# Attention masks applied as minima on VectorE in all four query chunks, with value products issued two key blocks at a time

**Profile.** The page is one execution under the profiler, slowest core; times in us unless marked ns, Lnnn a source line. Parts: engine busy times, 40 slices in busy tenths (PEclk is TensorE's granted clock), DMA queues, the critical chain, the costliest instruction groups (busy, mean ns, idle before and its releaser), DMA issues.

```text
span 1212.5 us, 19732 instructions; the slowest of 8 cores (1197.6 to 1212.5 us)
## 1 busy us (share of the span) xinstructions
PE 1128.2 (93%) x6037; PEld 481.3 (40%) x6037; DVE 622.4 (51%) x1166; ACT 551.9 (46%) x984; POOL 321.2 (26%) x798
## 2 busy tenths in 40 slices
PE   4998978899988999898999889999999999999996
PEld 2443433233332333333444344444444444444442
DVE  1467757664796612566656786842421432233233
ACT  1467768776899666766210433640131023103200
POOL 6367556540354200000006764510000000000000
PEclk9999989999999899999999999999999999999998
DMA  9627699574488162401648666781252144224011
GB/s 136 103 54 88 88 136 136 112 124 102 89 140 140 69 227 87 88 1 27 182 161 259 219 237 238 256 304 48 75 204 104 70 139 141 104 70 149 26 35 52
DMA packets 33349, 152.10 MB, mean 125 GB/s; under 512 B 4960, under 2 KB 5216, under 8 KB 26976
## 3 DMA queue, kind: packets, MB, share of 16 engines
q1 hardware_dynamic: 26352, 115.57, 28.1%
q0 software_dynamic: 6896, 35.28, 21.2%
HBM read 152.55 MB, written 54.53 MB: 171 GB/s over the span
## 4 chain that ended last, share of the span: by engine, by line
PE 82%; DMA 5%; issue 4%; ACT 4%; DVE 3%; POOL 2%; DVEq 0%; ACTq 0%; POOLq 0%; SPq 0%
PE psum L821 40%; PE psum L987 18%; PE psum L924 5%; PE psum L961 5%; PE psum L883 4%; PE psum L910 4%; PE psum L901 3%; PE psum L872 2%; ACT ptile L1061 1%; DMA w_gs<-w_g 1%; DMA xT<-x_t 1%; DMA sgr<-g_scr 1%; ACT rtmp L1030 1%; DMA g_scr<-sgs 1%; DMA w_cv<-w_cv 1%
## 5 line engine op out<-in xcount | busy, mean ns | idle before, releaser
L821 PE MATMUL psum<-mT,wup 128*128 128x512 bf16 x1024 | 224.8, 380 | 3.1 <-ACT mT L1105 2.3
L987 PE MATMUL psum<-w_dn,upT 128*128 128x512 bf16 x1024 | 221.7, 379 | 0.0
L1061 ACT ACTIVATE ptile<-psum 128x512 bf16<-128x512 f32 (+3 forms) x320 | 145.9, 538 | 48.5 <-PE psum L910 25.4
L821 PEld LDWEIGHTS psum<-mT,wup 128*128 128x128 bf16 x1024 | 100.0, 98 | 123.0 <-issue 5.2
L987 PEld LDWEIGHTS psum<-w_dn,upT 128*128 128x128 bf16 x1024 | 100.2, 98 | 120.8
L1114 ACT ACTIVATE rt<-psum 128x512 bf16<-128x512 f32 x128 | 75.7, 596 | 155.4 <-PE psum L821 153.0
L1275 DVE TENSOR_SCALAR_CACHE_REDUCE junk<-score,tk 128x512 bf16<-128x512 f32 (+6 forms) x70 | 107.9, 1541 | 47.4 <-POOL tk L1465 23.9
L821 PE MATMUL psum<-xT,w_gs 128*128 128x512 bf16 x512 | 122.6, 383 | 7.9 <-DMA w_gs<-w_g 5.8
L1424 POOL TENSOR_SCALAR mv<-mv 128x1 f32<-128x1 f32 (+1 forms) x36 | 12.2, 339 | 416.8 <-DVE mv L1141 412.1
L1396 DVE TENSOR_TENSOR upT<-rt 128x512 bf16<-128x512 bf16 x128 | 56.6, 449 | 125.4 <-ACT rt L1114 123.6
L1126 ACT ACTIVATE nn<-xr,mv 128x1024 f32<-128x1024 f32 x16 | 19.8, 1240 | 182.9 <-DVE mv L1145 182.9
(11 more groups left out here) (116 smaller groups left out, 1400.2 us busy)
## 6 DMA issues: line engine op xcount, KB each, us to landing
wup<-w_up_b SPq DMA_DIRECT2D x32, 1024.0 KB, 5.0
g_scr<-sgs SPq DMA_DIRECT2D x32, 512.0 KB, 4.9
sgr<-g_scr SPq DMA_DIRECT2D x32, 512.0 KB, 5.2
w_up_b<-w_up POOLq DMA_DIRECT2D x16, 512.0 KB, 10.0
w_dn_b<-w_down POOLq DMA_DIRECT2D x16, 512.0 KB, 8.4
w_dn<-w_dn_b SPq DMA_DIRECT2D x8, 1024.0 KB, 9.3
xr<-x SPq DMA_DIRECT2D x16, 512.0 KB, 4.9
h_scr<-nn SPq DMA_DIRECT2D x16, 512.0 KB, 3.7
```

The lines of the kernel that those rows point to most:

```text
L821: i = nc.tensor.matmul(p, w(c), x[:, c, :], start=(c == 0), stop=(c == n - 1))
L987: i = nc.tensor.matmul(b.f32, k.upT[f][:, t * 128:(t + 1) * 128], k.w_dn[f // 4][:, f % 4, half * 512:(half + 1) * 512], start=(f == 0), s ...
L1061: nc.scalar.activation(out=k.ptile[:, a % 4, g, 0:n], in_=ps.of(u + (g,)).f32[:, 0:n], func=AF.Exp, scale=0.125).then_inc(*done.on(("exp", ...
```

**Old kernel.**

| | before |
|---|---|
| median of the runs | 1206.31 us |
| profiled execution, its own time | 1213.52 us |
| its span on the slowest core (4) | 1212.5 us |
| TensorE busy | 1128.2 us (93%) |
| VectorE busy | 622.4 us (51%) |
| ScalarE busy | 551.9 us (46%) |
| GpSimd busy | 321.2 us (26%) |
| exponentials on ScalarE (L1061), 320 | 145.9 us, mean 538 ns |

**Computes.**

```python
logits = jnp.einsum("bqhd,bsd->bqhs", qib, ki)
score = jnp.einsum("bqh,bqhs->bqs", wib, jax.nn.relu(logits)) * idx_scale
score = jnp.where(causal[None], score, -jnp.inf)
_, sel = lax.top_k(score, k_sel)            # k_sel = 256
valid = sel <= t[None, :, None]
kg, vg = gather(k, sel), gather(v, sel)
att = jnp.einsum("bqgrd,bqkgd->bqgrk", qg, kg) * attn_scale
att = jnp.where(valid[:, :, None, None, :], att, -jnp.inf)
o = jnp.einsum("bqgrk,bqkgd->bqgrd", jax.nn.softmax(att), vg)
```

**Change tried.**

- The mask of all chunks is now 0 or 3e38, and VectorE applies it as a minimum on `ptile` for each `sc` unit; the identity matmuls that added it are gone.
- `pv` units take two key blocks (GROUP = 2): eight matmuls issued together, one completion event. The ring of `ptile` has eight slots instead of four.
- PSUM banks are shared anew: scores in banks 0 to 3, index logits in 0 to 4, attention accumulators in 4, 6 and 7, the index accumulator in 5, all else anywhere.
- The scheduler's table has shorter TensorE times for the units concerned, 0.1 us at each change of matmul shape ("rows": K of 64; "columns": 64 output partitions; "whole"), and a bonus of 20 ranks on TensorE for a unit of the current shape.

```diff
 NEG = -1.0e30
-MASKNEG = -30000.0
 KEEP = 3.0e38
...
-CLIPPED = (3,)
+RING = 8
+GROUP = 2
...
-    return [(kind, m, hp, j) for m in ms for hp in range(4) for j in range(4 * m + 4)]
+    return [(kind, m, hp, j) for m in ms for hp in range(4) for j in range(0, 4 * m + 4, GROUP if kind == "pv" else 1)]
...
+def pv_before(m, hp, j):
+    x = before(AT, AT_AT[m, hp, j], RING)
+    return ("pv",) + (x[:2] + (x[2] // GROUP * GROUP,) if len(x) > 1 else x)
...
     for hp in range(4):
-        for j in range(4 * m + 4):
-            units += [("sc", m, hp, j), ("pv", m, hp, j)]
+        for j0 in range(0, 4 * m + 4, GROUP):
+            units += [("sc", m, hp, j) for j in range(j0, j0 + GROUP)] + [("pv", m, hp, j0)]
         units += [("dn", m, hp), ("ym", m, hp)]
...
         n, m = ix_cols(i, kc), i // 4
-        part("pe", 1.5 * mm(n), [("any", ("kit", kc)), ("any", ("qi", hh, m)), ("pe", ("ixb",) + before(IX, IX_AT[i, kc, 2 * hh + 1], RELUS))], take=[("ixl", i, kc, 2 * hh), ("ixl", i, kc, 2 * hh + 1)])
+        part("pe", mm(n) + 0.02, [("any", ("kit", kc)), ("any", ("qi", hh, m)), ("pe", ("ixb",) + before(IX, IX_AT[i, kc, 2 * hh + 1], RELUS))], take=[("ixl", i, kc, 2 * hh), ("ixl", i, kc, 2 * hh + 1)])
     elif kind == "rl":
...
         m, nb = i // 4, min(8, i + 1 - j0)
-        free = all_on("pe", at_all("sc", [m - 2])) if m > 1 else []
+        free = all_on("dve", at_all("sc", [m - 2])) if m > 1 else []
         part("pe", nb * 0.06, [("dve", ("mask", i))] + free, take=[u])
...
         n = at_cols(m, j)
-        after = [("any", ("q", hp, m)), ("any", ("k", j // 4)), ("dve", ("const",)), ("pe", ("pv",) + before(AT, AT_AT[m, hp, j], 4))]
+        after = [("any", ("q", hp, m)), ("any", ("k", j // 4)), ("pe", pv_before(m, hp, j))]
         masked = [("any", ("mk", i, j0)) for i in range(max(2, 4 * m), 4 * m + 4) for j0 in range(0, i + 1, 8)]
-        if m in CLIPPED:
-            part("dve", 0.2 + n / 960, [("act", u)] + masked)
-        else:
-            after += masked
-        part("pe", (1.5 if m in CLIPPED else 3.5) * mm(n), after, take=[u + (0,), u + (1,)])
-        part("act", 2 * act_us(n), [("pe", u), ("pe", ("pv",) + before(AT, AT_AT[m, hp, j], 4))], frees=[u + (0,), u + (1,)])
+        part("dve", 0.2 + n / 960, [("act", u), ("dve", ("const",))] + masked)
+        part("pe", mm(n) + 0.02, after, take=[u + (0,), u + (1,)])
+        part("act", 2 * act_us(n), [("pe", u), ("pe", pv_before(m, hp, j))], frees=[u + (0,), u + (1,)])
     elif kind == "pv":
         _, m, hp, j = u
-        after = [("dve" if m in CLIPPED else "act", ("sc", m, hp, j)), ("any", ("v", j // 4))]
+        after = [("dve", ("sc", m, hp, x)) for x in range(j, j + GROUP)] + [("any", ("v", x // 4)) for x in range(j, j + GROUP)]
         if j > 0:
-            after.append(("pe", ("pv", m, hp, j - 1)))
-        part("pe", 2.2 * mm(at_cols(m, j)), after, take=[("acc", m, hp, 0), ("acc", m, hp, 1)] if j == 0 else [])
+            after.append(("pe", ("pv", m, hp, j - GROUP)))
+        part("pe", sum(2 * mm(at_cols(m, x)) + 0.02 for x in range(j, j + GROUP)), after, take=[("acc", m, hp, 0), ("acc", m, hp, 1)] if j == 0 else [])
     elif kind == "dn":
...
         n = 4 * m + hp
-        part("dve", 1.8, [("pe", ("pv", m, hp, 4 * m + 3)), ("dve", ("ym", (n - 1) // 4, (n - 1) % 4))])
+        part("dve", 1.8, [("pe", ("pv", m, hp, 4 * m + 4 - GROUP)), ("dve", ("ym", (n - 1) // 4, (n - 1) % 4))])
     elif kind == "ym":
...
 DMA_RATE = 0.18
+SAME_SHAPE = 20
+BANKS = {"sc": (0, 1, 2, 3), "ixl": (0, 1, 2, 3, 4), "acc": (4, 6, 7), "sacc": (5,)}
 URGENT = ("bis", "mask", "mk", "range", "ixe", "dn", "ym", "dw")
...
-def banks_for(group):
-    kind = group[0]
-    if kind == "acc":
-        return (6, 7, 0, 1, 2, 3, 4)
-    if kind == "sacc":
-        return (5,)
-    if kind in ("wo", "hT", "up", "down") or kind == "pp":
-        return tuple(range(8))
-    return (0, 1, 2, 3, 4, 6, 7)
+def shape_of(unit):
+    return {"sc": "rows", "ixa": "rows", "pv": "columns"}.get(unit[0], "whole")
...
                         continue
-                    if best is not None and rank[key] >= rank[best]:
+                    place = rank[key] - (SAME_SHAPE if e == "pe" and shape_of(key[1]) == shape else 0)
+                    if best is not None and place >= best_place:
                         continue
...
                         continue
-                    best, banks = key, chosen
+                    best, best_place, banks = key, place, chosen
                 if best is None:
...
                     bank_free[b] = float("inf")
+                if e == "pe" and shape_of(x.unit) != shape:
+                    us += 0.1
+                    shape = shape_of(x.unit)
                 end = now + us
...
         for g in groups:
-            usable = [b for b in banks_for(g) if bank_free[b] <= now and b not in taken]
+            usable = [b for b in BANKS.get(g[0], range(8)) if bank_free[b] <= now and b not in taken]
             if not usable:
...
-    k.ptile = at(166 * KB, "ptile", [4, 2, 512], BF16)
+    k.ptile = at(166 * KB, "ptile", [RING, 2, 512], BF16)
...
                 nc.tensor.matmul(banks[g].f32[:, 0:n], k.kT[64 * g:64 * g + 64, j * 128:(j + 1) * 128], k.qT[m][64 * g:64 * g + 64, hp, c0:512],
-                                 start=True, stop=m in CLIPPED).then_inc(*done.on(u + (g,)))
-            if m not in CLIPPED:
-                for i_ in range(max(2, 4 * m), 4 * m + 4):
-                    for j0 in range(0, i_ + 1, 8):
-                        pe.wait_ge(*by(("mk", i_, j0)).at(("mk", i_, j0)))
-                if m == 0:
-                    pe.wait_ge(*dve.at(("mask0",)))
-                for g in range(2):
-                    nc.tensor.matmul(banks[g].f32[:, 0:n], k.ident, k.maskT[m % 2][:, j, c0:512], start=False, stop=True).then_inc(*done.on(u + (g,)))
+                                 start=True, stop=True).then_inc(*done.on(u + (g,)))
             done.name(u)
         elif kind == "pv":
-            _, m, hp, j = u
-            n = at_cols(m, j)
-            if j == 0:
-                for g in range(2):
-                    bank(("acc", m, hp, g))
-            pe.wait_ge(*by(("v", j // 4)).at(("v", j // 4)))
+            _, m, hp, j0 = u
+            if j0 == 0:
+                for s in range(2):
+                    bank(("acc", m, hp, s))
             pe.wait_ge(*dve.at(("ones",)))
-            pt = k.ptile[:, AT_AT[m, hp, j] % 4, :, 0:n]
-            for s in range(2):
-                for g in range(2):
-                    pe.wait_ge(*(dve.at(("sc", m, hp, j)) if m in CLIPPED else act.at(("exp", m, hp, j, g))))
-                    i = nc.tensor.matmul(ps.of(("acc", m, hp, s)).f32[64 * g:64 * g + 64, 512 - n:512], k.ones if s else k.V[:, j, 64 * g:64 * g + 64], pt[:, g, :],
-                                         start=(j == 0), stop=(j == 4 * m + 3))
-                i.then_inc(*done.on(u + (s,)))
-            done.name(u)
+            for j in range(j0, j0 + GROUP):
+                n = at_cols(m, j)
+                pe.wait_ge(*by(("v", j // 4)).at(("v", j // 4)))
+                pe.wait_ge(*dve.at(("sc", m, hp, j)))
+                for s in range(2):
+                    for g in range(2):
+                        i = nc.tensor.matmul(ps.of(("acc", m, hp, s)).f32[64 * g:64 * g + 64, 512 - n:512], k.ones if s else k.V[:, j, 64 * g:64 * g + 64],
+                                             k.ptile[:, AT_AT[m, hp, j] % RING, g, 0:n], start=(j == 0), stop=(j == 4 * m + 3))
+            i.then_inc(*done.on(u))
         elif kind in ("cc", "cu", "cb"):
...
                 act.wait_ge(*pe.at(u + (g,)))
-                act.wait_ge(*pe.at(("pv",) + before(AT, a, 4)))
-                nc.scalar.activation(out=k.ptile[:, a % 4, g, 0:n], in_=ps.of(u + (g,)).f32[:, 0:n], func=AF.Exp, scale=0.125).then_inc(*done.on(("exp", m, hp, j, g)))
+                act.wait_ge(*pe.at(pv_before(m, hp, j)))
+                nc.scalar.activation(out=k.ptile[:, a % RING, g, 0:n], in_=ps.of(u + (g,)).f32[:, 0:n], func=AF.Exp, scale=0.125).then_inc(*done.on(("exp", m, hp, j, g)))
                 ps.of(u + (g,)).free(done, ("exp", m, hp, j, g))
...
                 nc.vector.tensor_copy(out=k.maskT[0][:, j, 128 * j:128 * j + 128], in_=k.triT).then_inc(*done.on(("mask0",)))
-            nc.vector.memset(k.maskT[0][:, 0, 128:256], 0.0).then_inc(*done.on(("mask0",)))
+            nc.vector.memset(k.maskT[0][:, 0, 128:256], KEEP).then_inc(*done.on(("mask0",)))
         elif kind == "ki":
...
                 v.wait_ge(*done.at(("cnt", i_, NIT - 1)))
-            kept = i_ // 4 in CLIPPED
-            nc.vector.tensor_scalar(out=k.junk[e][:, 0:n], in0=k.score[2 * (p % 2) + e][:, 0:n], scalar1=k.sm[p % 2][e][:, 10:11], scalar2=KEEP if kept else MASKNEG,
-                                    op0=ALU.is_ge if kept else ALU.is_lt, op1=ALU.mult).then_inc(*done.on(u))
```

(30 more changed lines are left out.)

**Effect.** Faster: a run takes 1.4% less time than it did.

The kernel after takes 1191.12 us (median; 1207.15 us before): ratio 0.9862, 95% interval 0.9831 to 0.9894. That is faster by 1.4%, 16 us, where 52 us were forecast. One of the four executions of each kernel was in the chip's slower state (1293 and 1319 us); medians include such executions, ratios leave them out.

What follows compares the result with a forecast made beforehand. The prediction took TensorE, busy 1128.2 of 1212.5 us, as the bound. From 1206.3 us it took 47 (mask matmuls), 8 (grouping, shapes) and 3 (index logits), and added 6 for new waits: 1154 us, range 1136 to 1180.

Steps and rivals of the forecast that it cites:

- The sum of TensorE's saved time is the gain, less 6 us for new waits: Whole kernel: TensorE savings of 47, 8 and 3 us come off 1206.3 us, 6 us go back, giving 1154 us.
- The term for waits: Whole kernel: a charge of 6 us for new waits, added back to the time after TensorE's savings.
- Filler isn't used up, so freed time is filled: After the last exponentials 59.69 us of plain projections are left; freed TensorE time is filled from there, moving the end forward.
- The minima: VectorE in attention: 96 minima add 53 us, but it has room; the ring of eight covers most of the longer way.
- shapes and grouping: Attention and index matmuls on TensorE: fewer shape changes save 8 us, index logits put together save 3 us.
- the split of banks: PSUM: four banks for scores and three for accumulators might starve TensorE; named only within the 1200 us counter-case.
- The strongest way to the other side: Attention: minima delay the bisection, split banks starve TensorE, about 50 us of waits eat the saving: 1200 us; no separate chance.

**Why the prediction was wrong.**

The direction was right and the size was not: 52 us were forecast and 16 came, a gain within 2%, to which the forecast gave a chance of 0.06.

**The main cause.** The mask matmuls held TensorE about 45 us (an estimate: 0.9 of the 50.7 us that they are shown busy, as the mean of the cores), but most of that time was not on the path that sets the end. With only the 192 mask matmuls left out of the kernel before, in an unchanged order and with nothing in their place, it took 1200.5 us against 1209.9: 9.4 us less. Much of what they had filled was time in which the other engines worked through the bisection: ten steps for each pair of blocks, each a count on ScalarE or VectorE and then three dependent small operations on GpSimd. With the counts and the GpSimd steps cut short in both kernels, the same removal took it from 1188.4 to 1162.7 us, 25.7 us less. So the bisection took back about 16 of the 45 us (give or take 4, an estimate from the intervals of the three ratios). Another 19 or so didn't come even then; that part stays open.

**What isn't shown.** These runs are in the order of the kernel before. In the changed kernel, in its own new order, the same cut of the bisection gave only about 6 us (1185.6 us, ratio 0.9811 against 0.9862). What holds that order back is not isolated. The traces show that it runs the bisection late: its last step starts at 456.1 us, against 415.4 in the kernel before (mean of the cores), and the last index scores that it needs are written 32 us later. Even with the bisection cut short that last step starts at 442.2 us. Nor is it shown which side of the bisection counts, the dependent steps or the time that its counts take of ScalarE: around 380 us in the kernel without mask matmuls, ScalarE was full with a count and four exponentials every 4.0 us while TensorE had about 2 us of work.

**"The sum of TensorE's saved time is the gain, less 6 us for new waits": this step failed.** It read a nearly full TensorE as the limit. But TensorE was full there because mask matmuls and gate products filled the time while the other engines worked through the bisection; it can be full and still have slack behind it. Cutting the bisection alone, with every mask matmul in place, made the kernel before 20 us faster (1208.1 to 1188.4). The term for waits was mis-sized, and one term was absent:

- Idle time. Without mask matmuls TensorE's idle time up to 800 us grew by 16.5 us (73.6 to 90.1, mean of the cores). In the changed kernel it grew by 10.9 (to 84.5).
- The clock. Without mask matmuls the mean granted clock fell from 0.990 to 0.974, and the remaining matmuls, the same instructions in the same order, were busy 12.0 us longer (1168.6 to 1180.6 us, groups summed, mean of the cores); 7.4 of it are value products. In the changed kernel the groups that the change doesn't touch (gates, convolution, index sums, projections and the rest) grew by 15.7 us: the convolution from 85.6 to 92.3 us, the index sums from 73.9 to 76.9. There the neighbours of each matmul changed too, so how much of it is the clock isn't separated. The forecast had no term for it. (For the removal alone, 45 us less 16.5 and 12.0 leave 16.5, and the mean core gained 10.8, from 1206.0 to 1195.2 us; the other 6 us I can't place.) In the rows the clock is low where TensorE has idled in many short waits: after three waits of about 2 us, at 384 to 388 us of the kernel without mask matmuls, it was 0.50, and a pair of value products took 0.42 us instead of 0.24. It isn't so everywhere: from 400 to 440 us of the changed kernel TensorE was busy 29.46 of 40 us at a clock of 1.00. The Trainium skill, "TensorE: Matmul & The Clock Gate", section "HAM oscillation — how this bites in real kernels", describes a kernel whose waits for transfers between bursts of matmuls throttle the clock again and again, and puts the extra time at half of the throttled time. The trace agrees in kind, with waits for exponentials in place of transfers; the costs above are from busy times.

For the changed kernel the terms close within 3 us: 45 us of mask matmuls and 7.5 us of shorter scores, logits and value products (54.9 to 49.9, 47.5 to 45.7, 115.8 to 115.1), less 10.9 of idle time and 15.7 of slower matmuls, leave 26. The mean core fell by 28.5 us in the profiled executions (1206.5 to 1178.0). The slowest core, which is what counts, fell by 24.1 (1212.5 to 1188.4), because the cores now lie further apart (1167.1 to 1188.4 us, before 1197.6 to 1212.5). The medians differ by only 16 us since the profiled execution of before (1213.5 us) was 6 us above its median.

**"Filler isn't used up, so freed time is filled": this was half the truth.** There was filler left at the end, but TensorE's order is fixed in advance and each engine works in line. A wait of 2.89 us for exponentials at 131 us stayed empty, because what came next in TensorE's order needed ScalarE, and ScalarE stood in front of a count that needed GpSimd. ScalarE also waits for the stores of gate tiles to DRAM, which free its two buffers: 12.2 us in the changed kernel instead of 3.6 (mean of the cores), and 32.5 us with the bisection cut short, which may be why that cut gave so little there. It is not shown to be a limit. The changed kernel with the old sharing of banks waited 3.6 us for stores and took longer (1203.2 us), and the kernel before without mask matmuls and with the short bisection waited 13.7 us and was the fastest of all (1162.7 us). No run took the stores away.

**The minima.** The forecast charged them almost nothing. In the new order that held: with minima cut to one column the kernel took 1191.6 us. With the minima in place of the mask matmuls and nothing else of the change, the kernel took 1211.9 us, ratio 1.0009, where leaving out the matmuls without a substitute gave 0.9926. So the exchange by itself was worth nothing; whether that is the price of the minima or of the order that the scheduler made anew for them, these runs don't tell.

**Shapes, grouping and banks.** I counted 11 us for shapes and grouping and took the split of banks as a risk. It was the other way about for the banks: with the old sharing put back, the changed kernel took 1203.2 us, ratio 0.9941 against 0.9862. So over half of the gain hangs on the split and the order that comes with it. The shorter scores, logits and value products are 7.5 us of busy time where 11 were forecast, but the value products, which I had put at as much as the scores, gave 0.7 us of it and the scores 5.0. The Trainium skill, "TensorEngine Tiling (Array Packing)", section "Key Properties", says that a change of tiling mode drains the engine. The trace of before agrees in that a change costs time: a lone pair of scores held TensorE 0.32 us, two pairs together 0.27 each; what happens inside the engine at the change no run shows. What the preference for shapes and the grouping are worth in the end wasn't measured alone.

**The strongest way to the other side** was named with its mechanism (the minima delay the bisection, four score banks starve TensorE, and waits eat the saving). The bisection did eat part of it, but without the delay by minima that I had in mind; and the banks did the opposite: with the old sharing TensorE waited 28.2 us before score matmuls, with the split 18.0. It deserved more than a fixed 6 us in the sum.

**What to carry to other kernels.**

An engine that is 95% busy in a stretch isn't shown to be its limit: if part of that work is filler or shares the stretch with a chain on other engines, work taken from it can come back as waits, and here on TensorE as a lower clock too. Before crediting freed time, look in the chain of waits for a sequence of dependent small steps, and at what stands in line behind each wait on an in-order engine. Leaving the work out altogether, with nothing in its place and the order unchanged, is a cheap test of what its removal is worth by itself: here it gave 9 of 45 us. Cutting the suspected chain instead is its counterpart: here it gave 20 us with the work still there.

**What the runs showed of the hardware that I had not expected.**

Taking matmuls away slowed the rest: with 50.7 us of them gone and nothing else changed, the mean granted clock went from 0.990 to 0.974 and the others were busy 12.0 us longer. The stores of gate tiles (512 KB each) landed in 5.2 us in the median on the slowest core of the kernel after and in 17.2 us at worst; two of the late ones (12.73 and 12.69 us in the chain of waits) fall between 160 and 280 us, where the DMA engines were 77 to 89% busy.
